# A two-layer convolution, attention and feed-forward trunk on eight cores: the layer norm's sums are taken for two groups at once, and two stages are reordered

**Trace summary.** The page is one execution under the profiler, slowest core; times in us unless marked ns, Lnnn a source line. Parts: engine busy times, 40 slices in busy tenths (PEclk is TensorE's granted clock), DMA queues, the critical chain, the costliest instruction groups (busy, mean ns, idle before and its releaser), DMA issues.

```text
span 3916.6 us, 55372 instructions; the slowest of 8 cores (3910.3 to 3916.6 us)
## 1 busy us (share of the span) xinstructions
PE 3785.9 (97%) x17818; PEld 1776.3 (45%) x18176; DVE 2579.8 (66%) x3384; ACT 1919.6 (49%) x3811; POOL 186.4 (5%) x379
## 2 busy tenths in 40 slices
PE   6999999999999999999999999999999999999998
PEld 2444444444444445444454444544445444454443
DVE  3648766487665876659666497564966658656677
ACT  3545445454455544455454464445645445453544
POOL 1000010000000000000010000100000000000000
PEclk9999999999999999999999999999999999999999
DMA  7553353533853246323475434544347523363242
GB/s 138 129 87 70 69 97 76 88 70 68 168 134 61 54 75 120 67 52 71 98 156 118 85 62 76 100 78 81 71 100 154 119 47 76 67 112 61 52 79 73
DMA packets 108807, 348.14 MB, mean 89 GB/s; under 512 B 11888, under 2 KB 46960, under 8 KB 83952
## 3 DMA queue, kind: packets, MB, share of 16 engines
q0 software_dynamic: 41760, 275.11, 39.5%
q1 hardware_dynamic: 66768, 69.46, 5.8%
HBM read 586.05 MB, written 16.78 MB: 154 GB/s over the span
## 4 chain that ended last, share of the span: by engine, by line
PE 78%; DVE 10%; issue 5%; ACT 4%; DMA 2%; SPq 1%; DVEq 0%; ACTq 0%; POOLq 0%; POOL 0%
PE ps L418 78%; DVE F L1095 4%; ACT AR L787 1%; DVE X L1092 1%; DVE GB L1095 1%; DVE H L1095 1%; DMA AR<-xT 1%; DMA AR<-AR 1%; ACT F L787 1%; DVE F L1311 1%; ACT RS L787 1%; DVE SQ L1092 1%; DVE AR L1092 0%; ACT L787 0%; SPq L1486 0%
## 5 line engine op out<-in xcount | busy, mean ns | idle before, releaser
L418 PE MATMUL ps<-H,RING 128*128 128x512 bf16 x10036 | 2255.3, 381 | 68.8 <-ACT F L787 20.4
L418 PEld LDWEIGHTS ps<-H,RING 128*128 128x128 bf16 x10240 | 1002.1, 98 | 1276.4 <-issue 106.6
L418 PE MATMUL ps<-AR,RING 128*128 128x512 bf16 x4766 | 1059.3, 379 | 5.2
L787 ACT ACTIVATE AR<-ps 128x512 bf16<-128x512 f32 (+1 forms) x1040 | 586.4, 598 | 615.7 <-PE ps L418 596.3
L1095 DVE SCALAR_TENSOR_TENSOR F<-AR,VEC,F 128x1024 f32<-128x1024 bf16 (+1 forms) x576 | 688.0, 1194 | 114.3 <-ACT F L787 72.6
L418 PEld LDWEIGHTS ps<-AR,RING 128*128 128x128 bf16 x4864 | 475.1, 98 | 574.5 <-issue 3.9
L1092 DVE TENSOR_TENSOR X<-ps,X 128x512 f32<-128x512 f32 x512 | 342.5, 686 | 260.8 <-PE ps L418 252.7
L787 ACT ACTIVATE SQ<-X 128x512 bf16<-128x512 f32 x384 | 240.6, 629 | 495.5 <-DVE X L1092 488.6
L787 ACT ACTIVATE GB<-F 128x1024 bf16<-128x1024 f32 (+1 forms) x224 | 206.9, 937 | 353.3 <-DVE F L1095 353.1
L1362 POOL DMA_DIRECT2D RING<-wst x280 | 149.7, 535 | 3435.4 <-PE ps L418 3398.9
L787 ACT ACTIVATE GB<-ps 128x512 bf16<-128x512 f32 x240 | 138.4, 601 | 344.4 <-PE ps L418 251.1
(11 more groups left out here) (79 smaller groups left out, 1911.0 us busy)
## 6 DMA issues: line engine op xcount, KB each, us to landing
RING<-wst POOLq DMA_DIRECT2D x184, 1024.0 KB, 9.3
RING<-wst POOLq DMA_DIRECT2D x64, 704.0 KB, 7.4
RING<-wst POOLq DMA_DIRECT2D x32, 768.0 KB, 6.4
AR<-AR SPq DMA_DIRECT2D x256, 64.0 KB, 4.7
X<-xT SPq DMA_DIRECT2D x64, 256.0 KB, 10.8
yT<-X SPq DMA_DIRECT2D x64, 256.0 KB, 7.8
AR<-xT SPq DMA_DIRECT2D x40, 256.0 KB, 7.6
WX<-wst POOLq DMA_DIRECT2D x8, 1280.0 KB, 17.6
```

What stands on the lines that cost most here:

```text
L418: return h.matmul(ps, lhsT=lhsT, rhs=rhs, start=start, stop=stop)
L787: return h.activation(out=out, in_=in_, func=func, **kw)
```

**Timings so far.**

| | before |
|---|---|
| time, median of 3 runs | 3918.44 us |
| profiled execution: its own time | 3918.11 us |
| profiled execution: span of its slowest core | 3916.6 us |
| TensorE (PE) busy | 3785.9 us, 97%, 17818 products |
| VectorE (DVE) busy | 2579.8 us, 66% |
| ScalarE (ACT) busy | 1919.6 us, 49% |
| granted TensorE clock, mean of the core | 0.995 |
| TensorE's waits named in the trace | 27.3 us on squares of x (14 times), 20.4 us on ScalarE's writes of F (9), 19.7 us on VectorE's writes of H (16), 16.1 us on a weight block (once) |
| chain of work that ended last | PE 78%, DVE 10%, issue 5%, ACT 4%, DMA 2% |

**Computes.**

```python
for l in range(DEPTH):
    h = rms_norm(x, mix_norm_g[l])
    a, gl, u_pool, g_conv, g_pool = jnp.split(h @ w_in[l], split_at, axis=-1)
    yc = a * jax.nn.sigmoid(gl)                                # 512 channels
    yc = causal_dwconv(yc, conv_dw_w[l]) + conv_dw_b[l]        # 31 taps
    yc = jax.nn.silu(layer_norm(yc, conv_ln_g[l], conv_ln_b[l]))
    ...
    x = x + merged @ w_out[l]
    ...                                                        # cross-attention
    hf = rms_norm(x, ffn_norm_g[l])
    up = causal_dwconv(hf @ w_up[l], ffn_dw_w[l])              # 3 taps, 2 * 2816 channels
    gate, val = jnp.split(up, 2, axis=-1)
    x = x + (jax.nn.gelu(gate) * val) @ w_down[l]
return rms_norm(x, final_norm_g)
```

**Modification.** Four things. (1) Conv layer norm: VectorE adds the `SQ` tiles of an even group and the odd one behind it, and TensorE takes one product for the two. (2) Feed-forward start: the gate chunk of pair 2 (first half) goes ahead of the four chunks of the second half, ScalarE computes the second half's norm factor one copy earlier and takes a logarithm of a constant before it. (3) Feed-forward pairs: pair 10 is worked whole like the others; on VectorE the operations of gate and value are interleaved, and the last product of a pair moves behind the first four operations of the next. (4) First unit: half of the first x tiles are loaded through ScalarE's queue, the first two weight blocks come in four pieces each (their layout in memory changed accordingly), mask, taps and vectors are loaded later, and the order of products alternates between the halves.

```diff
+DMA_SEMS += ["agl%d_%d" % (k, c) for k in range(2) for c in range(4)]
+FIRST_ORDER = ((0, 0), (1, 0), (0, 1), (1, 1), (2, 0), (2, 1), (3, 0), (3, 1))
 # TensorE, mixer
                 if i == 0:
                     w.wait_ge(*at("set"))
                     unit_sums(0, 0, range(8))
-                    lead(0)
-                    unit_sums(0, 1, range(8))
+                    for c, s in FIRST_ORDER:
+                        item(2 * c, s)
+                        item(2 * c + 1, s)
+                        if (c, s) == (0, 0):
+                            unit_sums(0, 1, range(8))
...
                 def ln_sum(g):
-                    w.wait_ge(*at("ys", i, g))
+                    w.wait_ge(*at("ysum", i, g))
                     w.wait_ge("mask", 16)
-                    mm(lnsum[:], ONESP, SQ[g % 4][:], g == 0, g == NG - 1).then_inc(sems[done("g_mix", "lnsum", i, g)], 1)
+                    mm(lnsum[:], ONESP, SQ[g % 4][:], g == 1, g == NG - 1).then_inc(sems[done("g_mix", "lnsum", i, g)], 1)
...
-                    if g >= 2:
+                    if g >= 3 and g % 2:
                         ln_sum(g - 2)
...
                 gate(5)
-                ln_sum(NG - 2)
                 ln_sum(NG - 1)
 # TensorE, feed-forward
-                    if p in (10, 21):
+                    if p == 21:
...
                 chunk("fv", 1, 0)
+                chunk("fg", 2, 0)
...
-                for p in range(2, 15):
+                chunk("fg", 2, 1)
+                both("fv", 2)
+                for p in range(3, 15):
                     pair(p)
 # ScalarE
+            def ready_ln():
+                w.wait_ge(*at("set"))
+                act(LNB[:], EPSB[:], AF.Ln, bias=EPSB[:], scale=1.0)
...
                 if i == 0:
+                    for c in range(1, 8, 2):
+                        h.dma_start(out=XT[0][c], in_=xT[0, c * 128:(c + 1) * 128, 0:ST]).then_inc(sems["xt%d_0" % c], 16)
                     unit_squares(0, 0, range(8))
                     unit_rstd(0, 0)
-                    unit_squares(0, 1, (0, 1))
                     sig(0, 0)
...
                     if g >= 4:
-                        w.wait_ge(*at("lnsum", i, g - 4))
+                        w.wait_ge(*at("lnsum", i, (g - 4) // 2 * 2 + 1))
...
+                    if p >= 2:
+                        w.wait_ge(*at("gelu", i, p - 2, 1))
                     act(fb, ps[:], AF.Identity, scale=vcol(lb + 80 + p * 3 + 2))...
...
                 gate(0, 0)
                 val(0, 0)
+                ready_ln()
+                norm_rstd(n, 1)
                 gate(1, 0)
-                norm_rstd(n, 1)
                 val(1, 0)
 # VectorE, mixer
+                def pair_sum(g):
+                    w.wait_ge(*at("ys", i, g))
+                    tt(SQ[g % 4][:], SQ[g % 4][:], SQ[(g - 1) % 4][:], ALU.add).then_inc(sems[done("v_mix", "ysum", i, g)], 1)
+
+                pair_sum(1)
                 for g in range(3, NG):
+                    if g >= 4 and g % 2 == 0:
+                        pair_sum(g - 1)
                     if g + 3 < NG:
                         taps_of(g + 3)
...
+                pair_sum(NG - 1)
 # VectorE, feed-forward
+                waiting = []
+                def product():
+                    p, x, a, z = waiting.pop(0)
+                    w.wait_ge(*at("cvb", i, p, x))
+                    w.wait_ge(*at("gelu", i, p, x))
+                    tt(ACTV[pair_slot(p)][:, a:z], GB(2 * p % 8)[:, a:z], GB((2 * p + 1) % 8)[:, a:z], ALU.mult)...
...
                         stt(fg[:, a:z], ug[:, 1 + a:1 + z], vcol(wg + 1), fg[:, a:z], ALU.mult, ALU.add)...
+                        if p == 21 and x == 1:
+                            product()
+                        w.wait_ge(*at("fc", "fv", i, p, x))
+                        h.tensor_scalar(out=fv[:, a:z], in0=uv[:, 2 + a:2 + z], scalar1=vcol(wv + 2), scalar2=None, op0=ALU.mult)...
                         w.wait_ge(*at("fg1", i, p, x))
                         stt(fg[:, a:z], ug[:, a:z], vcol(wg), fg[:, a:z], ALU.mult, ALU.add)...
-                        w.wait_ge(*at("fc", "fv", i, p, x))
-                        h.tensor_scalar(out=fv[:, a:z], in0=uv[:, 2 + a:2 + z], scalar1=vcol(wv + 2), scalar2=None, op0=ALU.mult)...
                         w.wait_ge(*at("fv2", i, p, x))
                         stt(fv[:, a:z], uv[:, 1 + a:1 + z], vcol(wv + 1), fv[:, a:z], ALU.mult, ALU.add)...
+                        if waiting:
+                            product()
                         w.wait_ge(*at("fv1", i, p, x))
                         stt(cvb[:, a:z], uv[:, a:z], vcol(wv), fv[:, a:z], ALU.mult, ALU.add)...
-                        w.wait_ge(*at("cvb", i, p, x))
-                        w.wait_ge(*at("gelu", i, p, x))
-                        tt(ACTV[pair_slot(p)][:, a:z], ge[:, a:z], cvb[:, a:z], ALU.mult)...
+                        waiting.append((p, x, a, z))
 # GpSimd and SyncE, start
-                    if m == 1:
-                        w.wait_ge("xt7_0", 16)
-                    elif 1 < m < NSLOT - 1:
-                        w.wait_ge("xt7_1", 16)
...
+            for c in range(4):
+                w.wait_ge("xt%d_%d" % ((5, 4, 7, 7)[c], c > 0), 16)
+                for k in range(2):
+                    off = BTAB["agl%d" % k][0] + c * 1024
+                    h.dma_start(out=RING(k)[:, c * 1024:(c + 1) * 1024], in_=wst[0, :, off:off + 1024]).then_inc(sems["agl%d_%d" % (k, c)], 16)
+            issued[0] = 2
             h.dma_start(out=MASKt[:], in_=masks).then_inc(sems["mask"], 16)
             h.dma_start(out=TAP[:], in_=taps).then_inc(sems["tap"], 16)
-            load_to(1)
...
+            load_ahead(0, 0, range(0, 8, 2))
             h.dma_start(out=VEC[:], in_=vecs).then_inc(sems["vec"], 16)
-            load_ahead(0, 0)
-            w.wait_ge("ring0", 16)
+            w.wait_ge("xt7_0", 16)
             load_ahead(0, 1)
```

More of the change, by code:

```diff
@@ L64, in kblock, with by_columns @@
     return np.ascontiguousarray(Wc.reshape(K // 128, 128, n).transpose(1, 0, 2).reshape(128, (K // 128) * n))
+def by_columns(blk):
+    return blk.reshape(128, 8, 4, 128).transpose(0, 2, 1, 3).reshape(128, 4096)
 def prep_layer_stream(inp, l):
@@ L78, in prep_layer_stream @@
     put("wx", wx)
-    put("agl0", kblock(w_in, r(0, 512)))
-    put("agl1", kblock(w_in, r(512, 1024)))
+    put("agl0", by_columns(kblock(w_in, r(0, 512))))
+    put("agl1", by_columns(kblock(w_in, r(512, 1024))))
     put("upb", kblock(w_in, r(1024, 1536)))
@@ L276, in build_nc @@
         EPSB = sb("EPS", 1, F32)
+        LNB = sb("LNB", 1, F32)
         F = [sb("F%d" % k, 1040, F32) for k in range(4)]
@@ L410, in landed @@
                 m = blk_no[i, name]
-                w.wait_ge("ring%d" % (m % NSLOT), 16 * (m // NSLOT + 1))
+                if m >= 2:
+                    w.wait_ge("ring%d" % (m % NSLOT), 16 * (m // NSLOT + (m % NSLOT >= 2)))
                 return RING(m)
@@ L453, in item @@
                     blk = landed(i, "agl0" if kind == "a" else "agl1")
+                    if i == 0:
+                        w.wait_ge("agl%d_%d" % (kind == "gl", c), 16)
                     ps = claim((kind, i, c, s), ("glu" if kind == "a" else "sig", i, c, s))
-                    from_h(n, ps, blk, 512, c * 128, s).then_inc(sems[done("g_mix", kind, i, c, s)], 1)
+                    from_h(n, ps, blk, 128, c * 1024, s).then_inc(sems[done("g_mix", kind, i, c, s)], 1)
                 def lead(s):
@@ L462, in lead @@
                         for ps, (kind, c) in zip(pss, items[:4]):
-                            ins = mm(ps[:], blks[kind == "gl"][:, kc * 512 + c * 128:kc * 512 + (c + 1) * 128], H(kc, s), kc == 0, kc == 7)
+                            ins = mm(ps[:], blks[kind == "gl"][:, c * 1024 + kc * 128:c * 1024 + (kc + 1) * 128], H(kc, s), kc == 0, kc == 7)
                             if kc == 7:
@@ L469, in mixer @@
                     unit_sums(0, 0, range(8))
-                    lead(0)
-                    unit_sums(0, 1, range(8))
[L472 to L480, removed]
+                    for c, s in FIRST_ORDER:
[3 more added lines that the diff above has]
+                            unit_sums(0, 1, range(8))
+                else:
+                    for k in range(8):
+                        item(k, 0)
+                        if k == 0 and l == 0:
+                            unit_sums(u, 1, (6, 7))
+                        if k == 1:
+                            norm_sum(n, 1)
+                    lead(1)
+                    for k in range(4, 8):
+                        item(k, 1)
                 used_up(i, "agl0", "a", i, 3, 1)
@@ L735, in ffn @@
                         for s in range(2):
-                            w.wait_ge(*at("act", i, kc, s if kc == 10 else 1))
+                            w.wait_ge(*at("act", i, kc, 1))
                             col = kc * 256 + oc % 2 * 128
@@ L829, in mixer @@
                 if i == 0:
+                    for c in range(1, 8, 2):
```

(51 more changed lines are left out.)

**Outcome.** Change in run time: +0.25%.

The changed kernel is slower than before by a quarter of a per cent: the ratio is 1.0025, with a 95% interval from 1.0016 to 1.0034. In numbers that is about 3926 us against 3918 us, where 3869 us was forecast.

The account below looks back on a forecast made before the run. TensorE, busy for 97% of the span, was taken to bound the kernel almost everywhere. Mask products 13 - 6, feed-forward 32 and start 10 summed to 49 us saved, so 3869 us, range 3845 to 3900 us.

Parts of the forecast that it names:

- Feed-forward start: Feed-forward, each of 8 units: gate chunk moved forward and earlier norm factor cover most of the 2.10 us H wait, regaining 1.8 us.
- Pair 10: Feed-forward, each of 8 units: working it whole, gate and value interleaved, covers most of a 2.52 us ScalarE wait, regaining 2.2 us.
- The mask products: Conv layer norm: 64 of 128 go at 0.21 us each, saving 13 us; 6 us given back as TensorE waits for VectorE.
- The start: Kernel start: first weight products begin near 26 us instead of 40.62 us; after some is given back, 10 us gained.
- The way out: Slower case: mask products hold TensorE some 6 us per unit, feed-forward waits move behind the next bank; about 3930 us.

**Why the prediction was wrong.**

The forecast was 49 us faster and the kernel became about 8 us slower (ratio 1.0025). The main cause is one chunk of products. In the feed-forward part the gate chunk of pair 2 was moved ahead of four others to fill a wait of 2.1 us, and TensorE then stood still for 6.87 us before pair 3 in each of the 8 units, with some 3 us at half clock behind it. With that chunk alone put back the changed kernel took 3862.6 us (0.9857 of before); with that chunk alone moved in the old kernel it took 3946.3 us (1.0077).

- **Feed-forward start, forecast to regain 1.8 us in each unit: this is the step that failed.** It counted the length of the moved chunk, eight products and 1.7 us, against the wait that it fills, and did not ask which bank it takes and when that bank is read. ScalarE reads it only behind the GELUs of pairs 0 and 1, and in a ring of eight banks it is met again eight claims later. Moved from ninth to fifth claim, it is met at the thirteenth instead of the seventeenth, 6.9 us of products earlier, while ScalarE's read stays at the same place. In place of 1.8 us regained, 6.87 + 1.7 - 2.10 = 6.5 us were lost in each unit, 1.7 us of them through the clock behind the wait. The Trainium skill, "PSUM — Partial Sum Buffer", section "Engine vs sequencer instructions", says that ScalarE's queue is strictly first in, first out; the trace agrees, for the copy at 311.90 us waits behind the GELU at 310.75 us although the products that it reads had ended near 294 us.
- **The clock behind the wait was not in the sum.** After 6.87 us without products the granted clock is 0.50 in the next 2 us and 0.74 in the 2 us after, worth 1.7 us in the mean of the 8 units. In the kernel before, the waits of 2.1 and 2.5 us left it at 1.00 in the first unit, but six of the sixteen such waits (2.1 to 2.8 us) in all units are followed by half clock, at 1.7 us each: 10 us that the forecast did not count as something to be regained. The Trainium skill, "TensorE: Matmul & The Clock Gate", section "Wait — 56ns, not 53.3ns?", gives 426.7 ns from start to start for 512 columns at 1.2 GHz and 215.7 ns at 2.4 GHz; the traces here agree, with 0.216 us at full clock (448 products in 96.85 us) and weight loads 0.43 us apart at the granted half clock.
- **Pair 10, forecast at 2.2 us in each unit: right.** Worked whole, with gate and value interleaved, the gap of 2.52 us behind it is gone; with the chunk put back, 448 products run without a gap across it, and of the 20.4 us that TensorE waited for ScalarE's F nothing is left. The runs do not part the whole pair from the interleaving.
- **The mask products, forecast at 13 us saved and 6 us given back: the saving was right, the price too small.** Their waits grew by 14.2 us, from 3.7 to 17.9 us, most of it in the three units where the last unit's final norm stands in VectorE's queue as well. With single mask products put back the time was 1.0014 of before against 1.0025, with intervals that overlap; 2.4 us less in that comparison, and 2.6 us less in the one with the chunk put back as well, point to a small loss.
- **The start, forecast at 10 us: too small.** The first conv group came 21.4 us earlier (18.0 to 21.4 us in the four runs with the new start), and 18.9 us were left at the first feed-forward part. The first weight product started at 16.18 us instead of near 26 us, and H was applied 11.24 us earlier as well, which the forecast had left out: it had moved only the weights. The runs do not part the share of the second queue for x from that of the weights and taps that load later.
- **The way out that was named and underrated.** The forecast did say that the feed-forward waits might merely move behind the next bank, to about 3930 us, if the mask products also held TensorE for some 6 us in each unit. That condition did not come: they waited 17.9 us in all 8 units together. And the feed-forward wait did not merely move, it grew from 2.1 to 6.87 us. That the time lies near 3930 us is therefore in part luck, though the direction was seen. It stood outside the stated range, since the claims had not been followed through the eight banks.

With that one chunk put back the change gained 56 us, where 49 us had been forecast, but this does not bear the sum out term by term. Of the 56 us some 20 us are the waits behind pair 10, 6 us the waits for H (19.7 down to 13.6 us, from the earlier norm factor alone, where 14 us had been forecast with the chunk), 10 us the half clock behind the short waits, which no term held, some 18 us the start, and the pairing takes some 3 us away where 7 us had been forecast to its credit. The errors partly cancel.

**What to carry to other kernels.**

Before a product is moved forward to fill a wait, number the claims of the banks: the moved product's bank comes up again a ring's length later, and the reader's queue decides when it is free. Filling 2.1 us cost 6.9 us here, as only TensorE's order was moved and ScalarE's was not. No run tries the other half; in the changed kernel ScalarE sits idle for 3.12 us before the GELU of pair 1, with that chunk's products done, so an earlier read there is the thing to try next. And an operation of 0.42 us put between two engines costs what stands in front of it in the queue, not its own length: in the three dense units a mask product waited 1.0 to 1.9 us at four places.

**What was not expected of the hardware.**

The size of a wait mattered beyond its length. Behind 6.87 us without products in the first unit the granted clock stood at 0.50 and 0.74 in two stretches of 2 us; behind 2.10 and 2.52 us in the first unit of the kernel before it was 1.00 throughout. It is no fixed matter of length, though: in later units of the kernel before, stretches of 4 us around the same short waits show 0.59 to 0.91. Here are the two behind the wait of 2.11 us for H in the second unit:

```profile
796.00:800.00 4.00, 3.18 (x9) 1.23 (x10) 4.00 (x7) 0.31 (x1) 0.00 (x0) 0.68 0.00 0
800.00:804.00 4.00, 4.00 (x18) 1.77 (x17) 1.31 (x2) 0.00 (x0) 0.00 (x0) 0.89 0.02 4
```

Summed over stretches of 4 us, the granted clock falls short of full by 19.4 us before, 38.9 us after, and 8.9 us with the chunk put back.

Also, a granted clock of 1.00 at the very start is not a measurement. In the kernel before, this stretch reads 1.00 while only 9 products stand in it, and weight loads follow each other every 0.43 us, twice the 0.216 us at full clock:

```profile
40.00:44.00 4.00, 3.38 (x9) 1.18 (x10) 0.00 (x0) 0.00 (x0) 0.00 (x0) 1.00 0.98 154
```

The trace's first record of the granted clock begins at 46.51 us, and a stretch without a record reads 1.00. The weight loads fit this: they stand 0.43 us apart up to 46.54 us and 0.21 to 0.22 us apart from there. In the changed kernel the first record begins at 22.50 us, and there too weight loads stand 0.43 us apart until then. So the shortfalls above leave out the slow products at the start.
